# The extra expert pass moved into the run of expert passes, routing cut into parts inside a step, and the inverse's blocks in other buffers

**Trace summary.** How to read it: one execution, slowest core, us unless ns; L and a number is a source line. 1 busy time by engine, 2 the same in 40 slices (tenths; PEclk the granted TensorE clock), 3 DMA queues, 4 the chain that set the end, 5 groups by cost and what they waited for, 6 DMA issues and landing times. The chain is left out here.

```text
span 1157.0 us, 13480 instructions
## 1 busy us (share of the span) xinstructions
PE 984.0 (85%) x5387; PEld 552.3 (48%) x5387; DVE 429.2 (37%) x970; ACT 178.6 (15%) x378; POOL 231.8 (20%) x233
## 2 busy tenths in 40 slices
PE   7999999999788899888898986259999999994583
PEld 4666666655447456656565653223333333331231
DVE  0434332576002445566656744203211111110066
ACT  1222232011012101111011100011111111110012
POOL 1011110320015402231323112221211112101047
PEclk9999999999895789999999998569999999998787
DMA  6011110311608031130114033925999999995094
GB/s 261 19 37 37 37 37 19 73 37 45 176 20 296 0 91 44 40 119 10 46 37 155 10 109 115 385 59 199 387 415 420 411 408 394 392 387 220 0 336 164
DMA packets 61149, 186.52 MB, mean 161 GB/s; under 512 B 22920, under 2 KB 36264, under 8 KB 51528
## 3 DMA queue, kind: packets, MB, share of 16 engines
q1 hardware_dynamic: 34320, 157.20, 35.4%
q0 software_dynamic: 8208, 19.09, 4.4%
q10 hardware_dynamic: 18560, 9.38, 2.9%
HBM read 164.75 MB, written 30.01 MB: 168 GB/s over the span
## 5 line engine op out<-in xcount | busy, mean ns | idle before, releaser
L369 PE MATMUL pj<-xT,wblk 128*128 128x384 f32 (+1 forms) x960 | 299.9, 474 | 19.1 <-DMA xT<-in_xt_dram 8.4
L369 PEld LDWEIGHTS pj<-xT,wblk 128*128 128x128 f32 x960 | 183.2, 192 | 130.6 <-issue 16.6
L1710 PE MATMUL e<-space,xgT 128*32 128x512 f32 x1056 | 171.4, 595 | 7.0 <-issue 5.8
L1105 PE MATMUL b<-space 128*128 128x512 f32 x288 | 143.6, 645 | 16.9 <-DVE xt L1421 16.9
L1105 PEld LDWEIGHTS b<-space 128*128 128x128 f32 x288 | 56.2, 205 | 79.8 <-issue 61.1
L1710 PE MATMUL e<-space,acT 128*32 128x512 f32 x576 | 86.8, 592 | 0.7 <-ACT acT L1779 0.7
L1710 PE MATMUL e<-szT,acT 128*32 128x512 f32 x192 | 86.3, 592 | 0.0
L1710 PEld LDWEIGHTS e<-space,xgT 128*32 128x32 f32 x1056 | 46.4, 110 | 66.6 <-issue 61.3
L1823 DVE SCALAR_TENSOR_TENSOR ac<-sg,lst,e 128x256 f32<-128x256 f32 x24 | 11.5, 480 | 165.3 <-ACT sg L1775 165.3
L1710 PE MATMUL e<-qkvT,xgT 128*32 128x512 f32 x480 | 72.5, 606 | 0.0
L1658 POOL DMA_INDIRECT picked_dram<-yo,lst x24 | 24.1, 1004 | 229.8 <-PE e L1696 184.1
(11 more groups left out here) (313 smaller groups left out, 1155.5 us busy)
## 6 DMA issues: line engine op xcount, KB each, us to landing
space<-in_w_gate_up_dram SPq DMA_DIRECT2D x22, 2048.0 KB, 22.0
space<-in_w_down_dram SPq DMA_DIRECT2D x25, 1024.0 KB, 12.6
qkvT<-in_w_gate_up_dram SPq DMA_DIRECT2D x11, 2048.0 KB, 17.0
wblk<-in_wcol_dram SPq DMA_DIRECT2D x20, 512.0 KB, 3.4
szT<-in_w_down_dram SPq DMA_DIRECT2D x8, 1024.0 KB, 18.9
picked<-picked_dram SPq DMA_DIRECT2D x8, 1024.0 KB, 6.6
qkvT<-h_dram SPq DMA_DIRECT2D x9, 512.0 KB, 11.0
space<-in_w_out_dram SPq DMA_DIRECT2D x1, 4096.0 KB, 21.7
```

Of the source, the lines that this page charges most:

```text
L369: last = pe.matmul(pj[par][:, bank * 512:bank * 512 + m], wblk[par][:, k, :], xT[:, k, a:a + m], start=(k == 0), stop=(k == KT - 1))
L1105: last = pe.matmul(b[6 + half][:, :], src[:, kk, :], wout[:, k, half * 512:(half + 1) * 512], start=(k == H), stop=(k == H - 1))
L1710: last = pe.matmul(out[at, :], lhsT[:, at], theirs if j == GROUP - 1 else mine, start=start, stop=stop)
```

**Timings so far.**

| | value |
|---|---|
| median of 3 runs | 1154.92 us (1152.85 to 1159.08) |
| profiled execution, its own time | 1158.83 us |
| its span | 1157.0 us |
| busy: PE, DVE, POOL, ACT | 984.0, 429.2, 231.8, 178.6 us |
| 0 to 330 us: PE busy, granted clock, DMA share | 310.90 us, 0.99, 0.21 |
| 330 to 650 us | 275.11 us, 0.89, 0.23 |
| 650 to 1075 us | 349.82 us, 0.91, 0.74 |
| 1075 to 1157 us | 48.19 us, 0.79, 0.49 |

**Task.**

```python
proj = x @ w_in
ya = gated_delta(short_conv(q, k, v), beta, g, z)      # 4 heads of 128, chunked delta rule
yb = multi_scale_pooling(proj[..., COL_P:])
mix = concat([ya, yb]) @ w_out
h = layer_norm(ALPHA * x + mix, ln1_g, ln1_b)
# hier_moe(h):
lg = h @ w_rg + b_rg                                   # 4 groups; the best one is taken
le = (h @ w_re + b_re) of the best group               # 8 experts in it; the best two
wk = softmax(top2(le)) * softmax(lg)[best]
y = sum over the two of wk * ((silu(h @ w_gate[e]) * (h @ w_up[e])) @ w_down[e])
out = layer_norm(ALPHA * h + y, ln2_g, ln2_b)
```

**Modification.** It has four parts.

1. In block 1 the four arrays of the inverse lie in `cv`, `raw[0]`, `raw[1]` and `sums`. ACT's wait for `x_out` stands behind the four `silu_z`. Waits for the last readers of `cv` and `raw` are added.
2. In block 2 POOL's three clears stand behind its first `gtri`, and PE turns k and q of the first tile ahead of its first wait for `gtri`.
3. `choose(r)` becomes `choose_group`, `choose_experts` and `weights_of`. For all tiles but the last they run inside step r+1: behind `moments(r+1)`, behind the copy of `Y` (for tile 7 behind `normalise(8)`), and ahead of the wait for the logits of tile r+1. ACT's two exponentials (`weigh`) move likewise.
4. The overflow loop stands between passes 5 and 6 (`QO = 6`) on PE, ACT and DVE. It has its own buffers (in `rows_of`, `gates_of`) and semaphores. SP fetches the list and the weights (3 MB) after its loads of pass 5; POOL gathers behind `gather(8)` and scatters ahead of `scatter(4)`. `overflow_order` stands ahead of pass 0 on DVE. SP's loads of `hres` wait for the overflow's scatter.

```diff
-            atb, xb, xtb, ub32 = (blocks(gates_of[:, k * NB32 * SUB:(k + 1) * NB32 * SUB]) for k in range(4))
+            atb, xb, xtb, ub32 = (blocks(a[:, 0:NB32 * SUB]) for a in (cv, raw[0], raw[1], sums))
...
                             e.wait_ge(a32_out, 16)
+                            e.wait_ge(conv_read, NCONV)
...
-                    e.wait_ge(x_out, 16 * (2 * P // SUB + H))
                     silu_z(0)
                     silu_z(1)
                     silu_z(2)
                     silu_z(3)
+                    e.wait_ge(x_out, 16 * (2 * P // SUB + H))
...
-                    pool.memset(on, 0.0).then_inc(cleared2, 1)
-                    pool.memset(xt[:, :], 0.0).then_inc(cleared2, 1)
-                    pool.memset(st, 0.0).then_inc(st_ready, 1)
...
                             pool.tensor_tensor(gtri, mid(tri, H), bc(gdec[:, ORDER[p], :], P), ALU.mult
                                                ).then_inc(gtri_ready, 1)
+                        if p == SAMPLE:
+                            pool.memset(on, 0.0).then_inc(cleared2, 1)
+                            pool.memset(xt[:, :], 0.0).then_inc(cleared2, 1)
+                            pool.memset(st, 0.0).then_inc(st_ready, 1)
...
+                        if p == SAMPLE:
+                            turn(b[4], lambda hh: qkvT[:, ORDER[p], H + hh, :])
+                            turn(b[5], lambda hh: qkvT[:, ORDER[p], hh, :]).then_inc(turned, 1)
                         if p is not None:
                             e.wait_ge(gtri_ready, p + 1)
...
                         if r is not None:
                             moments(r)
+                        if r is not None and r >= 1:
+                            choose_group(r - 1)
...
                             dve.tensor_tensor(Y[:, :, :], heads(b[0]), mid(C("m32"), H), ALU.mult
                                               ).then_inc(y32_ready, 1)
+                        if r is not None and 1 <= r < LAST:
+                            choose_experts(r - 1)
...
                         if r is not None:
                             normalise(r)
+                        if r == LAST:
+                            choose_experts(r - 1)
...
                         if r is not None:
+                            if r >= 1:
+                                weights_of(r - 1)
                             e.wait_ge(lg_done, r + 1)
-                            wait(e, gexp_ready, r)
                             if r >= 1:
                                 place(r - 1)
                             dve.tensor_tensor(logits[:, :], b[1][:, 0:G + NE], brt[:, :], ALU.add).then_inc(lg_ready, 1)
-                            e.wait_ge(lg_ready, r + 1)
-                            choose(r)
                     steps(step)
+                    e.wait_ge(lg_ready, NT)
+                    choose_group(LAST)
+                    choose_experts(LAST)
+                    weights_of(LAST)
...
+                    def body(q):
+                        expert = e.value_load(order[0:1, ds(q, 1), 0], min_val=0, max_val=NE - 1)
+                        row = e.value_load(order[0:1, ds(q, 1), 1], min_val=0, max_val=NE * SLOTS)
+                        e.wait_ge(ov_scattered, 16 * q + 16)
+                        sp.dma_start(olst[:, :], tab_d[ds(row, P), :]).then_inc(ov_listed, 16)
+                        e.wait_ge(ov_dn_done, q + 1)
+                        sp.dma_start(wgu_o, gu_rows(expert)).then_inc(ov_in, 16)
+                        sp.dma_start(wdn_o, dn_rows(expert)).then_inc(ov_in, 16)
+
                     for q in range(NA, NPASS):
+                        if q == QO:
+                            e.wait_ge(gu_done, EARLY)
+                            overflow(e, body)
...
+                    more = e.value_load(novl[0:1, 0:1], min_val=0, max_val=MAXOV)
+                    e.wait_ge(ov_scattered, more * 16 + 16)
                     for t in range(NT):
                         sp.dma_start(hres[:, t, :], h_d[t * P:(t + 1) * P, :]).then_inc(hres_in, 16)
...
+                        if q == QO - 1:
+                            carry_wait(0)
+                            carry_wait(1)
+                            overflow(e, body)
                         if q >= 1:
                             scatter(q - 1)
...
+                    def body(q):
+                        e.wait_ge(xgT_ready, 2 * QO + 4)
+                        e.wait_ge(ov_gathered, 16 * q + 16)
+                        for c in range(KT):
+                            bank, at = b[c // H], (c % H) * P
+                            done = pe.transpose(bank[:, at:at + P], xg_o[:, c * P:(c + 1) * P], C("ident"))
+                        done.then_inc(ov_turned, 1)
+                        e.wait_ge(ov_xT_ready, 2 * q + 2)
+                        e.wait_ge(ov_in, 32 * q + 32)
+                        for c in range(KT):
+                            done = pe.matmul(b[2][:, :], xgT_o[:, c, :], wgu_o[:, c, :], start=(c == 0),
+                                             stop=(c == KT - 1))
...
                             turn_x(q + 1, (q + 1) % 2)
+                        if q == QO:
+                            overflow(e, body)
                         gate_up(q)
...
+                    overflow_order(e)
                     x_turned_v(e, 0, 0)
```

More of the change, by code:

```diff
@@ L1276, in flat, with weigh @@
                         return a[:, :, :].rearrange("p h d -> p (h d)")
+                    def weigh(r):
+                        e.wait_ge(top_ready, r + 1)
+                        act.activation(e4[:, :], logits[:, 0:G], ACT.Exp, bias=nmx[:, :]).then_inc(gexp_ready, 1)
+                        e.wait_ge(gap_ready, r + 1)
+                        act.activation(ex[:, :], dl[:, :], ACT.Exp).then_inc(ex_ready, 1)
                     def step(p, i, a, r):
@@ L1696, in turn_x @@
                             last = pe.transpose(bank[:, at:at + P], xg[k][:, c * P:(c + 1) * P], C("ident"))
+                            if i == 1 and c == 0:
+                                last.then_inc(ov_dn_done, 1)
                         last.then_inc(xg_turned, 1)
@@ L1735, in down, with body @@
                         done.then_inc(dn_done, 1)
+                    def body(q):
+                        e.wait_ge(xgT_ready, 2 * QO + 4)
[9 more added lines that the diff above has]
+                                             stop=(c == KT - 1))
+                        done.then_inc(ov_gu_done, 1)
+                        e.wait_ge(ov_ac_ready, q + 1)
+                        for c in range(FE // P):
+                            done = pe.transpose(b[4][:, c * P:(c + 1) * P], ac_o[:, c * P:(c + 1) * P], C("ident"))
+                        done.then_inc(ov_ac_turned, 1)
+                        e.wait_ge(ov_acT_ready, q + 1)
+                        e.wait_ge(yo_ready, 2 * QO - 2)
+                        for half in range(2):
+                            for c in range(FE // P):
+                                done = pe.matmul(b[6 + half][:, :], acT_o[:, c, :],
+                                                 wdn_o[:, c, half * 512:(half + 1) * 512],
+                                                 start=(c == 0), stop=(c == FE // P - 1))
+                        done.then_inc(ov_dn_done, 1)
+                        e.wait_ge(ov_yo_ready, 2 * q + 2)
                     e.wait_ge(gathered[0], 16)
@@ L1798, in _ @@
                             x_turned_s(e, q + 1, (q + 1) % 2)
+                        if q == QO:
+                            overflow(e, body)
                         silu(e, q, q % 2)
                         if q >= 1:
[L1801 removed]
+                            yo_free(e, q - 1)
                             out_s(e, q - 1, (q - 1) % 2)
                         ac_turned_s(e, q, q % 2)
[L1804 removed]
+                    yo_free(e, last)
                     out_s(e, last, last % 2)
[L1807 to L1814 removed]
                 def x_turned_v(e, i, k):
```

164 lines of the change are left out of this document (80 added, 84 removed).

**Forecast.** PE bounds the kernel, so its standstills and slow stretches were priced: 5.3 + 1.2 + 25.4 + 13.6 = 45.5 us off 1158.83 gives 1113.3, by the median 1109.4; forecast 1111 us, spanning 1105 to 1118, range with rivals 1098 to 1127.

**Effect.** The kernel now needs 3.2% less time.

The changed kernel takes 1120.35 us (median of 4 runs, 1118.42 to 1121.82), the kernel before on the same occasions 1155.1. The ratio is 0.9679, 95% interval 0.9655 to 0.9703: 3.2% faster, 34.7 us. The profiled execution of the changed kernel took 1120.97 us, with a span of 1119.1, against 1158.83 and 1157.0 before. In the comparison of the two traces the gain is therefore 37.9 us.

A forecast was written before the change was run, and what follows sets the result against it.

The forecast's parts named there:

- the half of 1.53 us of clock that I took back: End of block 1, last 96 matmuls: 1.53 us lost at the lower clock, half of it counted as gained.
- the transposes that I counted at nothing: Start of block 2: 8 transposes no longer behind the sum, counted as no gain; if they count, the gain is 2.0 us.
- The clears, which I feared: Start of block 2: POOL's clears, now later, might hold up what needs them, making the gain 0.
- The five long waits with their slow matmuls: Block 2 steps: five PE waits for `take_mix` of 2.98 us, plus 1.72 us of slow matmuls each, gone: 22.5 us.
- The short ones: Block 2 steps: two short waits for `take_mix`, 1.9 us together, half gained: 0.9 us.
- the tail: Last tile of block 2: `take_mix` starts 2.7 us earlier, less 0.7: 2.0 us gained.
- The cover that I called thin: Block 2, DVE's 2.85 us idle before L1500 covers `choose_experts` (2.7 us); 1.4 us short if L1383 is slow.
- The feared slow instruction: Block 2 routing on DVE: L1383 took 1.76 us against 0.21 beside POOL's work; moved routing could bring such slowness elsewhere.
- I take 5.5 of the 7.0 us back: Block 3: the pause lets later passes' weights arrive, saving 5.5 of PE's 7.0 us of waits from 813 to 1030.
- served at once: Rival, overflow gather between passes 5 and 6: tokens ready, the 6.1 us wait is nil; 1105 us, chance 0.12.
- The rival in which the overflow costs inside almost what it cost outside: Between passes 5 and 6: gather waits 12 us more, body 19.4 us, part 4 gains about 0; 1124 us, chance 0.16.
- the slower rival: Block 3: TensorE stays at its lower clock after the pause, 11.9 us more per pass; six passes give 1182 us, chance 0.02.

**Why the prediction was right, and where its sum was off.**

The time, 1120.35, is in the range, and the change is faster as forecast, by 34.7 us where the sum said 45.5 and the headline 44. Of the parts:

- **Part 1**: forecast 5.3, measured 5.35 in the traces (4.4 alone). Of the half of 1.53 us of clock that I took back nothing came: 31.18 against 31.27 us. In its place ACT's last DMA issue ended 0.7 us earlier. The step was right to a microsecond, partly by luck: two errors of 0.7 to 0.8 us cancel.
- **Part 2**: forecast 1.2, measured 2.0, at the upper end, but not for the reason that I gave for it. All of the gain is at the first sum, which begins 3.49 us after block 1's last group where it was 5.45: the eight transposes ahead of it take 1.08 us and not the 1.9 that I put for them. From the first sum to the second step's transposes are 12.39 us where it was 12.41, so the transposes that I counted at nothing did count nothing. The first sum now runs in 1.13 us and not 2.07, but the second takes 2.07 and not 1.12, behind its wait of 3.73 us. The clears, which I feared, held up nothing.
- **Part 3**: forecast 25.4, measured 24.4 from first to last logits, 21.9 alone. The five long waits with their slow matmuls gave 4.6, 4.9, 5.0, 3.3 and 5.2 us, 23.0 where I had 22.5. The short ones gave 0.1 (I had 0.9) and the tail 1.4 (I had 2.0). The cover that I called thin held: even with the experts' part moved only the last tile lost 1.9 us. The feared slow instruction appeared once, in the last tile, where POOL adds beside it (the timeline's rows at 692 us, DVE and POOL):

```profile
692.11 2.40 DVE L1379 SCALAR_TENSOR_TENSOR ge<-les,m,cst 128x8 f32<-128x8 f32 x1
...
692.15 2.34 POOL L1077 TENSOR_TENSOR h<-h,lnb 128x1024 f32<-128x1024 f32 x1 [2.97 <-DVE h L1469]
```

It takes 2.40 us where the same line takes 0.22 elsewhere, and it lay off the path: PE waited there for POOL's `h`. The Trainium skill ("GPSIMD Engine Reference", section "8. Key points") says that the two engines share their way to SBUF and contend when VectorE's instruction has two inputs in SBUF. The trace agrees: this one reads `les` and a constant.

- **Part 4** is what was mis-sized: forecast 13.6, measured 6.0. The chain that it removes and the pause that it puts in are the ones forecast. Behind the last pass 31.9 us went (I had 32.6), and `overflow_order` cost 0.2 (I had 0.4). The insertion was 27.6 and not 24.1: the wait 8.5 and not 6.1, since I let the tokens land right behind `gather(8)`, and their small packets take another 6 us at full DMA; the body 19.05 with its exit, and not 17 + 1, because the clock stayed low through the sixteen matmuls (9.49 us; before 10.10). The largest miss is the term "I take 5.5 of the 7.0 us back": it was 1.9. A pause lets no more weights arrive than there are buffers free. After 818 us DMA ran dry; the view of windows (length, busy times of PE, its loads, DVE, ACT, POOL, then granted clock, DMA share, GB/s):

```profile
804.00:813.00 9.00, 0.69 (x7) 0.45 (x5) 0.96 (x2) 1.04 (x3) 0.00 (x0) 0.68 1.02 430
...
818.00:843.00 25.00, 22.41 (x124) 8.55 (x123) 1.76 (x4) 1.86 (x5) 3.26 (x4) 0.94 0.34 135
```

From 818 to 843 its share is 0.34. SP issues nothing between 804 and 842 us: it waits for the buffer of a pass that PE doesn't run (view of waits of SP, 800 to 850 us):

```profile
SPq L869 <- PE e L1770: 49.3, 2, 38.5
```

The run with the pause at pass 12, with 1.6 us of waits behind it, is the other half: before the change the first wait of the passes stood at 908 us, in pass 12, so at pass 6 there was nothing yet to catch up.

The rivals: the one that called the gather "served at once" was wrong: its landing took 14 to 17 us in the changed kernel and six of the runs, and 10.1 in the one with the pause at pass 12. Turns between the queues there are: SP's 2 MB made no difference to the gather. But it stands behind the transfers of its own queue, and its many small packets cost turns. The Trainium skill ("DMA: Bandwidth & Descriptors", "Queues, rings and completion order") says that the turns go by packets. The trace fits with it as far as it goes: in the last 6 us 168 packets with 0.03 MB took turns with 246 of 10 KB each, and alone the gather's 144 landed in 2.2 us. Whether the profile's packets are the page's no run shows. What I had drawn from it, that taking turns means being quick, doesn't follow.

The rival in which the overflow costs inside almost what it cost outside came half true in its sum (6.0 us of gain, between 13.6 and 0). Its body of 19.4 us was right (19.05); its wait of 12 us more was 2.4 more, and its cause, a line behind the 3 MB, is what the run without 2 MB of them speaks against. The clock came back within the body, so the slower rival did not come: the passes behind run at 11.68 us.

Between the traces 37.9 us were gained and between the medians 34.7: the profiled execution of before was 3.7 us above its median, and that of the changed kernel 0.6.

**What to carry to other kernels.**

Work that stands alone behind a loop is worth moving into it, but price what it brings there: first the age of its inputs (ask one step earlier, here some 10 us for two changed indices), then what the pause does to a prefetcher, which can refill its free buffers once and no more. Where an instruction stream makes another engine wait, take the work out from ahead of the instruction that is waited for, and put it where its own engine is idle anyway: moved as one piece right behind that instruction it gave 2.4 us of 24, and in idle times further down it gave all. There even a piece of 4.0 us did no harm in an idle time of 2.35, as more idle time followed. And price a small gather in a busy core by what is ahead of it in its own queue and by its number of packets, not by its bytes.

**What the hardware showed that I had not expected.**

While DMA was full, GpSimd's queue moved 1.74 of 12.45 MB in 30 us (14.7% of the DMA's time), and removing 2 MB from SP's queue changed the landing of its gather by +1.0 us. That gather has 144 packets with hardly any bytes; it landed in 2.2 us alone and in 14 to 17 us in most runs, the last 6 of them its own packets beside SP's large ones. TensorE's granted clock was 0.75 of full over the 27.6 us of the overflow with the wait ahead of it; without the wait it was 1.00, and the same sixteen matmuls took 7.13 us instead of 9.49. One 8.5 us wait thus cost 10.8.
